# RWKV projection and preparation as one stage in another order, with r, k and v as sums of three rounded products

### What does this kernel compute?

```python
xx = pad(x, one token back)[:, :-1] - x
xr, xw, xk, xv, xa, xg = [x + xx * mix[i] for i in range(6)]
r = xr @ w_rkv[0];  k = xk @ w_rkv[1];  v = xv @ w_rkv[2]          # 512x1024 by 1024x1024 each
w = -softplus(-(w0 + tanh(xw @ w1) @ w2)) - 0.5;  decay = exp(-exp(w))
a = sigmoid(a0 + (xa @ a1) @ a2)                                    # inner width 64
g = sigmoid(xg @ g1) @ g2                                           # inner width 160
kk = (k * k_k) per head;  kk = kk / max(sqrt(sum(kk * kk)), 1e-12)  # 16 heads of 64
k = k * (1 + (a - 1) * k_a)
y = wkv7_scan(r, decay, k, v, -kk, kk * a)
bonus = sum(r * k * r_k per head) * v
```

### Which lines change?

`rwkv_front` takes the place of `rwkv_project` and `rwkv_prepare`. In one stage it does:

- The low-rank inputs come first, then r, k, w with the norms between, a, decay, g with the spreads between, the first half of v, four times bonus and transposed v, the second half of v, four more. There are seven banks for units and one, `psum_norm`, for the norms.
- r, k and v are split as in the attention projection. A half of a stream (4 units) is two half-products (`cut`) of 4 units x 4 steps x 3 products. Weights come in twelve quarters of 1 MB in three slots of 2 MB (two for the last four). A quarter lands in slices 0 to 3 of its slot, ACT casts it to slices 4 to 7, and DVE overwrites the raw quarter with the rest. The streams are split likewise, into buffers whose content is then no longer needed.
- The norms: ACT squares k times k_k into `square`; PE sums the squares of all heads into 16 rows with `head_ones`; one root, one clamp and one inverse over 16 rows; `head_spread` spreads each pair of heads back over 128 rows, and DVE multiplies k, k_k and the spread in one instruction. POOL keeps only a times kk, and copies four slices of the bonus from `product` to `bonus_T`.
- SP stores x before the parameters, loads the low-rank weights next, and stores v at the end.
- The tiles that are used in both types are made twice in one place (`big_rounded`).

The core of the diff:

```diff
+    c["head_ones"] = of_head.astype(np.float32)
...
-def rwkv_project(nc, m, r_T, k_T, value, logit, a_T, g_T, x_T, dx_T, mixes, weights):
+def rwkv_front(nc, m, r_T, k_T, value, logit, a_T, g_T, decay_T, kk_T, bonus_T, mix, weights, rounded):
...
+        units = [("w in", 0), ("a in", 0), ("g in", 0), ("g in", 1)]
+        units += [("r", f) for f in range(KD)] + [("k", f) for f in range(KD)]
+        units += [("w", n) for n in range(2 * NT)] + [("a", f) for f in range(KD)] + [("decay", f) for f in range(KD)]
...
+        slots = [weights[0][:], weights[1][:], product]
+        slot_of = [q % 3 if q < 8 else q % 2 for q in range(12)]
...
+        def quarter_freed(engine, q):
+            if q % 2 == 0:
+                engine.wait_ge(first_half_done, q // 2 + 1)
+            else:
+                engine.wait_ge(unit_done, at["rkv"[q // 4], 4 * (q % 4 // 2) + 3] + 1)
...
         def _(sp):
+            sp.dma_start(m.x_dram.rearrange("(t p) d -> p t d", p=P), m.stream[:]).then_inc(x_saved, 16)
             sp.dma_start(m.params[:], m.a["params"]).then_inc(params_loaded, 16)
...
+            load_quarter(0)
+            load_quarter(1)
...
+            sp.wait_ge(unit_done, at["g in", 1] + 1)
+            load_quarter(2)
...
+            for q in range(3, 12):
+                quarter_freed(sp, max(before for before in range(q) if slot_of[before] == slot_of[q]))
+                load_quarter(q)
+            sp.wait_ge(unit_taken_act, taken[at["v", 7]])
             sp.dma_start(m.v_dram.rearrange("(t p) d -> p t d", p=P), value[:]).then_inc(v_stored, 16)
             sp.wait_ge(v_stored, 16)
...
         def _(pool):
...
+            for f in range(KD):
+                pool.wait_ge(unit_taken_dve, taken[at["spread", f]])
+                pool.wait_ge(change_ready, f + 1)
+                nc.gpsimd.tensor_tensor(a_T[:, f, :], a_T[:, f, :], kk_T[:, f, :], ALU.mult).then_inc(kka_made, 1)
+            pool.wait_ge(unit_done, at["v", 7] + 1)
+            pool.wait_ge(unit_taken_dve, taken[at["bonus", 3]])
+            pool.tensor_copy(bonus_T[:, 0:4, :], product[:, 0:4, :]).then_inc(bonus_moved, 1)
...
         def _(pe):
...
+            def projected(s, half):
+                x_parts = (split_high[s], split_low[s])
+                for cut in range(2):
+                    q = 4 * s + 2 * half + cut
+                    slot = slots_rounded[slot_of[q]]
+                    w_parts = (slot[:, 4:8, :], slot[:, 0:4, :])
+                    pe.wait_ge(w_low_made, q + 1)
+                    if half == 0:
+                        pe.wait_ge(x_low_made, 2 * s + cut + 1)
+                    for f in range(4):
...
+                        for k in range(4):
+                            for i, j in ((0, 0), (0, 1), (1, 0)):
...
+                                mm = nc.tensor.matmul(bank[:], left, right, start=(cut == 0 and k == 0 and i + j == 0), stop=(cut == 1 and k == 3 and i == 1))
...
+            for i in range(2 * NT):
...
+                nc.tensor.matmul(bank[:], tanh_w[0:LORA_W + 1, t * P:(t + 1) * P], low_out[0:LORA_W + 1, 0, half * 512:(half + 1) * 512],
+                                 start=True, stop=True).then_inc(unit_done, 1)
+                pe.wait_ge(square_ready, i + 1)
+                mm = nc.tensor.matmul(psum_norm[heads, :], head_ones[:, i, :], square[:, i, :], start=(i == 0), stop=(i == KD - 1))
...
+                nc.tensor.matmul(bank[:], head_spread[:, f, :], norm, start=True, stop=True).then_inc(unit_done, 1)
+            projected(2, 0)
+            for f in range(4):
+                bonus_and_turn(f)
+            projected(2, 1)
+            for f in range(4, KD):
+                bonus_and_turn(f)
...
         def _(act):
...
+            for h in range(4):
+                if h == 1:
+                    cast_x(1, 0)
+                    cast_x(1, 1)
+                if h == 3:
+                    cast_x(2, 0)
+                    cast_x(2, 1)
+                if h < 3:
+                    cast_w(2 * h + 3)
+                for f in range(4):
+                    take("rk"[h // 2], 4 * (h % 2) + f)
+                if h < 2:
+                    cast_w(2 * h + 4)
+            cast_w(8)
+            act.wait_ge(one_less_set, 1)
+            for i in range(2 * NT):
+                nc.scalar.activation(square[:, i, :], k_T[:, i, :], ACT.Square, scale=par[:, PARAM["k_k"], i:i + 1]).then_inc(square_ready, 1)
+                take("w", i)
+                if i == 3:
+                    cast_w(9)
+            for f in range(KD):
+                take("a", f)
+                if f == 3:
+                    act.wait_ge(norm_summed, 1)
+                    nc.scalar.activation(norm, psum_norm[heads, :], ACT.Sqrt).then_inc(norm_ready, 1)
...
         def _(dve):
...
+            for tile, row in zip(lora_mix, (1, 4, 5)):
+                mix_stream(tile, row)
+            mix_stream(split_raw[0], 0)
...
+            dve.wait_ge(norm_ready, 1)
+            c.link(nc.vector.tensor_scalar(norm, norm, 1e-12, None, ALU.max))
+            nc.vector.reciprocal(norm, norm).then_inc(norm_inverted, 1)
             for f in range(KD):
...
+                keys(f)
+            low_w(10)
+            for f in range(2):
+                bonus(f)
+            low_w(11)
+            for f in range(2, KD):
+                bonus(f)
```

More of the change, by code:

```diff
@@ L1316, in sem @@
             return m.stage_semaphore(nc, name)
[L1318 to L1321, removed]
@@ L1337, in rwkv_project @@
-        block = ctx.enter_context(nc.Block())
+        v_T = inner
+        heads = slice(P - 32, P - 32 + 2 * PAIRS)
+        norm, head_spread = inner[heads, 3, :], inner[heads, 0:2, :].rearrange("p a (f n) -> p (a f) n", n=P)
+        product = logit[:].rearrange("p t (h n) -> p (t h) n", n=SEQ)
+        square = kk_T
+        low_in = value[:].rearrange("p t (h n) -> p (t h) n", n=SEQ)
+        low_out = value
+        lora_mix = [g_T, a_T, product]
+        split_raw = [mix, kk_T, mix]
+        split_high, split_low = [[rounded[name][:] for name in names] for names in (("gate", "up", "stream"), ("mix", "kk", "mix"))]
@@ new lines, in bonus_and_turn @@
+            def bonus_and_turn(f):
+                n = at["bonus", f]
+                bank = take_bank(n)
+                pe.wait_ge(product_ready, f + 1)
+                nc.tensor.matmul(bank[:], pair_ones[:], product[:, f, :], start=True, stop=True).then_inc(unit_done, 1)
+                n = at["turn", f]
+                bank = take_bank(n)
+                pe.wait_ge(unit_taken_act, taken[at["v", 4 * (f // 4) + 3]])
+                for t in range(NT):
+                    tr = nc.tensor.transpose(bank[:, t * P:(t + 1) * P], value[:, t, f * P:(f + 1) * P], m.ident[:])
+                tr.then_inc(unit_done, 1)
@@ L1427, in _, with take @@
+            def take(name, i):
+                n = at[name, i]
                 act.wait_ge(unit_done, n + 1)
-                src = banks[n % 4]
+                src = banks[n % TURNING]
                 if name in ("r", "k"):
@@ new lines, in _ @@
+            for f in range(KD):
+                take("decay", f)
+            for f in range(KD):
+                nc.scalar.activation(product[:, f, :], a_T[:, f, :], ACT.Identity, bias=one_less[:, f:f + 1],
+                                     scale=par[:, PARAM["k_a"], f:f + 1]).then_inc(change_ready, 1)
+                take("g", f)
+            for h in range(2):
+                if h == 0:
+                    cast_w(10)
+                for n in range(4):
+                    take("v", 4 * h + n)
+                if h == 0:
+                    take("turn", 0)
+                    take("turn", 1)
+                    cast_w(11)
+                    take("turn", 2)
+                    take("turn", 3)
@@ L1447, in _ @@
+            for f in range(4, KD):
+                take("turn", f)
         @block.vector
```

378 lines of the change are left out of this document (188 added, 190 removed).

### What does the profiler show before the change?

One profiled execution on the slowest core, in us unless ns is written; L12 is line 12 of the kernel. 1 busy time (PEld: TensorE's weight loads), 2 busy tenths in 40 slices (PEclk: granted clock), 3 DMA queues, 4 the chain that ended last, 5 costly groups with the idle time before them and its releaser, 6 DMA issues. The chain is left out here.

```text
span 2147.8 us, 34733 instructions
## 1 busy us (share of the span) xinstructions
PE 1784.3 (83%) x14340; PEld 1114.7 (52%) x14340; DVE 620.4 (29%) x1244; ACT 358.3 (17%) x656; POOL 318.6 (15%) x375
## 2 busy tenths in 40 slices
PE   7999886999998988079989579988779999989870
PEld 6776545555555544034433379953555555545440
DVE  4428532111111101431120967744321111101114
ACT  3115310000000000200004434430100000000002
POOL 0000011111111110200000342222111112111102
PEclk9999895999999999589999779997769999999995
DMA  7113116799999998232220011123367999999963
GB/s 256 40 44 153 60 49 266 300 396 417 417 418 417 418 417 362 102 128 70 77 83 3 0 25 27 34 94 137 145 238 307 399 417 417 417 417 417 418 286 139
DMA packets 112098, 495.48 MB, mean 231 GB/s; under 512 B 34377, under 2 KB 36809, under 8 KB 61634
## 3 DMA queue, kind: packets, MB, share of 16 engines
q1 hardware_dynamic: 99778, 476.37, 55.4%
q0 software_dynamic: 12160, 16.83, 2.2%
HBM read 485.78 MB, written 30.41 MB: 240 GB/s over the span
## 5 line engine op out<-in xcount | busy, mean ns | idle before, releaser
L557 PE MATMUL psum_gate_e<-w_gate,x_T_e 128*64 128x256 f32 x2432 | 297.8, 403 | 46.1 <-DMA w_gate<-in_moe_w_gate 46.0
L570 PE MATMUL psum_y_e<-w_down,u_T_e 128*64 128x512 f32 x1216 | 275.0, 596 | 29.3 <-issue 29.3
L557 PE MATMUL psum_up_e<-w_up,x_T_e 128*64 128x256 f32 x2432 | 274.8, 379 | 0.0
L557 PEld LDWEIGHTS psum_gate_e<-w_gate,x_T_e 128*64 128x64 f32 x2432 | 178.4, 145 | 146.5 <-DMA w_gate<-in_moe_w_gate 50.5
L557 PEld LDWEIGHTS psum_up_e<-w_up,x_T_e 128*64 128x64 f32 x2432 | 201.5, 137 | 87.4 <-issue 32.5
L509 POOL DMA_INDIRECT y_dram<-y_e,slot_rows x76 | 77.3, 1017 | 801.7 <-DVE y_e L693 788.2
L570 PEld LDWEIGHTS psum_y_e<-w_down,u_T_e 128*64 128x64 f32 x1216 | 92.2, 136 | 167.1 <-issue 165.7
L649 ACT COPY x_T_e<-psum_xT_e 128x512 f32<-128x512 f32 x76 | 44.6, 586 | 661.1 <-PE psum_xT_e L549 661.1
L690 DVE COPY u_T_e<-psum_uT_e 128x256 f32<-128x256 f32 x76 | 32.3, 425 | 383.2 <-PE psum_uT_e L563 383.2
L693 DVE COPY y_e<-psum_y_e 128x512 f32<-128x512 f32 x76 | 52.6, 692 | 268.1 <-PE psum_y_e L570 268.1
L687 DVE TENSOR_TENSOR u_e<-silu_e,psum_up_e 128x256 f32<-128x256 f32 x76 | 32.1, 422 | 260.6 <-PE psum_up_e L557 260.6
(11 more groups left out here) (292 smaller groups left out, 2312.2 us busy)
## 6 DMA issues: line engine op xcount, KB each, us to landing
w_gate<-in_moe_w_gate SPq DMA_DIRECT2D x64, 2048.0 KB, 27.6
w_up<-in_moe_w_up SPq DMA_DIRECT2D x64, 2048.0 KB, 30.7
w_down<-in_moe_w_down SPq DMA_DIRECT2D x64, 2048.0 KB, 25.7
w_rwkv<-in_odd_w_rkv SPq DMA_DIRECT2D x6, 2048.0 KB, 8.2
pair_c<-y_dram SPq DMA_DIRECT2D x8, 1024.0 KB, 7.9
w_gate<-in_even_w_in SPq DMA_DIRECT2D x6, 1024.0 KB, 6.3
w_up<-in_even_w_in SPq DMA_DIRECT2D x6, 1024.0 KB, 10.7
w_out<-in_even_w_out SPq DMA_DIRECT2D x1, 4096.0 KB, 18.1
```

Of the source, the lines that this page charges most:

```text
L557: mm = nc.tensor.matmul(bank[c * SLOTS:(c + 1) * SLOTS, 0:HALF], x_T[i][:, q, half * SLOTS:(half + 1) * SLOTS], w[:, k, c * HALF:(c + 1) * ...
L570: mm = nc.tensor.matmul(psum_y[i][c * SLOTS:(c + 1) * SLOTS, :], u_T[i][:, q, half * SLOTS:(half + 1) * SLOTS], w[:, k, c * 512:(c + 1) * ...
```

### How long did it take before?

| | us |
|---|---|
| runs | 2146.24, 2156.95, 2160.98 |
| median | 2156.95 |
| the profiled execution | 2149.62 |
| its span, first to last instruction | 2147.8 |

### What was expected?

PE was taken to bound the first stage but not the second. The new terms sum to 249.4 us against 321.7, 72.3 less, so the 2156.95 median becomes 2085; own range 2068 to 2100, with rival A's price 2064 to 2110.

### What happened to the run time?

New time over old: 0.9731, so faster.

The changed kernel takes 2094.19 us (median of 4 runs, 2092.11 to 2100.59), the kernel before beside it 2154.84. The ratio is 0.9731 [0.9709, 0.9754], so 60.6 us less by the medians; the two profiled executions, 2149.6 and 2093.0 us, differ by 56.6. The forecast was 72.3 less. About 12 us of the gain did not come by the medians, and 15.7 by the two profiled executions.

The account below looks back on a forecast made before the run.

Parts of the forecast that it names:

- Start: Before the joined stage's first product: 18.2 becomes 14.2 us, waiting for one mix and the low-rank weights; ends 13.4 and 17.1.
- tail: Stage end: SP's store of v after its last copy, with copy and barrier 8.7 us; ends 6.4 and 14.
- r, k, v: The three streams as rounded products 0.227 us apart: 169.2 becomes 130.8 us, with late weights costed at nothing.
- rivals A: Chains of ACT and DVE beside PE become the bound in places: 20 us more, 2105; chance 0.20.
- Rival B: In r, k, v PE's waits drop the granted clock, so rounded products run at half clock: 2202 us; chance 0.03.
- Rival C: In r, k, v the rounding brings nothing, three products take today's 0.858 us, only the order counts: 2119; chance 0.05.
- rival D: In r, k, v loads and products overlap to a distance of 0.13 us, saving another 56 us: 2029; chance 0.02.
- w with the norms, 7.1 becomes 19.7 us: Norm products stand between the w products: 16.2 us for eight pairs, 2.3 first wait, about 1.2 for a second cast.
- a, 7.1 us: The a products keep 7.1 us; ACT's square root and two table loads of 1.28 us cost PE nothing, no drain.
- decay, 7.1 us: Eight groups of four products, 0.89 us each, with DVE's clamp and reciprocal done beside them.
- g with the spreads, 25.4 us: Each spread adds another product of 1.06 us to g's turn: 16.9 becomes 25.4 us, eight turns of 3.17.
- Clears, 1.0 us: At the scan's start POOL clears 32 semaphores, not 17: 1.0 us for 15 more, ends 0 and 1.2.

Follow-up runs that it names:

- the fourth: The changed kernel with r, k and v as plain float32 products, without the casts and subtracts, in the new order; 2105.56 us, ratio 0.9774.
- first kernel: The changed kernel with the key squares made earlier on ACT, four of them ahead of the ninth cast, into the place of decay_T; 2074.07 us, ratio 0.9636.
- third kernel: The changed kernel with all eight g products first and the eight spreads after them, not by turns; 2105.11 us (profiled run 2078.57), ratio 0.9774.
- ninth kernel: The kernel before the change with 15 more, unused semaphores in the preparation, so POOL clears 32 and not 17; 2154.13 us, ratio 1.0002.
- fifth kernel: The changed kernel with the eight w products in a row and the eight norm products behind them; 2067.11 us, ratio 0.9613.
- second kernel: The first kernel with a wait of PE put back ahead of w, until ACT has cast the next weight quarter; 2099.25 us, ratio 0.9751.

### Why was the prediction right and where it was wrong?

The range of 2064 to 2110 around the forecast of 2085 held 2094.19, and the direction and the main terms were right. That the total came so near is partly luck: two misses of 20.1 and 8.6 us have opposite signs. By its steps:

- **Start, low-rank inputs, v with bonus and turns, tail:** each within 0.8 us of its term. The gap of 9.1 us is gone, and the store of v ends the stage, 7.0 us where 7.8 and the barrier stood.
- **r, k, v:** the clock stayed at 1.00 and no half-product waited for weights, so rivals A and B did not come about there. The distance of two products is 0.2325 us in r and k (384 products in 89.3 us) and 0.231 in v (192 in 44.4), not 0.227 as in attention: 2.1 and 0.8 us more. With them the term of rounding is 33.9 - 2.9 = 31.0 us, and the fourth against the first kernel measured 31.5. Rival C falls; rival D too. Rival B's pace had a weak source: over 14.0 to 14.9, where its two products stand 0.43 us apart, the granted clock is recorded as 1.00. The third kernel shows that pace at a recorded 0.50: there v's first products, from 1109.68 to 1110.96, start 0.43 us apart. The Trainium skill's 131 ns (TensorE: Matmul & The Clock Gate, "Back-to-back issue gap") doesn't agree with this stream either.
- **"w with the norms, 7.1 becomes 19.7 us":** this is the step that failed, and with it "a, 7.1 us" and "decay, 7.1 us". Its terms were right one by one: the wait 2.3 (measured 2.23), the pairs 16.2 (16.0 in the first kernel), the whole 19.7 (19.5 in the third, where the clock stayed). What was missing is what the wait does to the granted clock: I priced it at its length, and the clock then lay at 0.50 into "decay", 20.1 us more in three pieces. The trace of the kernel before had such a case, in the finish, where PE waits 4.33 us ahead of products over 16 rows:

```profile
1451.46 14.02 PE L2168 MATMUL psum_scale<-gn_root,head_spread 16*128 16x512 f32 x16 [4.33 <-DVE gn_root L2187]
```

  These sixteen take 14.0 us at a granted clock of 0.50, 0.88 us each, twice the 0.43 us of one of the two instructions of a float32 product in the earlier trace rows. Rival B named just this mechanism, a clock that falls because PE waits, but I looked for it only in r, k and v.
- **"g with the spreads, 25.4 us":** mis-sized by 8.6 us. I added a product's length for each spread; it measured nothing, since the spread ran beside the product over 32 rows. The Trainium skill (TensorE: Matmul & The Clock Gate, "The mechanism") says that products in different strips of 32 rows overlap, with starts about 4 ns apart; the trace agrees, with starts 0.01 us or less apart. This error hid nearly half of the other.
- **a:** the table loads cost their 1.28 us and no drain. In the profile after, one load starts at 1089.36 and the square root behind it at 1090.65, another at 1091.26 and the next sigmoid at 1092.56. PE waited for nothing there.
- **Clears, 1.0 us:** measured 0.95, and 0.9 in the ninth kernel.
- **The range of the forecast itself, 2068 to 2100:** the upper end follows from the ends it names. The lower doesn't: start 0.8, tail 2.3, clears 1.0 and 7 us between runs are 11 us, which is 2074. The first and fifth kernels, at 2074 and 2067, show what the order gives when the clock stays.
- **Other stages:** the prediction called itself wrong if a later stage moved by over 3 us, and the scan did, by 7. Of that 0.95 is the clears; about 4 us on the mean of eight profiles are real and unexplained, the rest differs between executions.

Together: 72.3 forecast, less 12.2 in the stage (+20.1, +2.1 and -8.6 are the large ones), less some 4 in the scan, leaves 56; the profiled executions have 56.6, the medians 60.6. That these agree to a microsecond is partly chance: in the profiled pair the scan had 6.1 us more beside the clears, the stage started 2.7 us later, and the unchanged rest was 5.4 us shorter.

What stays open: why these rounded products stand 0.2325 us apart, why the same 2.23 us wait kept the clock in one profiled execution and lost it in another (and, by their times and mean clocks, in seven more), from what length on a wait loses it, and what slows groups of products in the scan.

### What carries over to other kernels?

A wait on PE may cost more than its length, so look at what follows it: here it was a run of products with few rows or columns, and the low clock behind a wait of 2.23 us cost another 20 us. Cover such a wait with products that don't depend on it (here the eight of w, one loop moved, some 26 us by the traces). Wide products aren't free of it either: the first ones behind a long wait are slow too (at most 1221 ns where 592 is usual), but they had the clock back soon: at the start of the changed stage products over 128 rows ran at 0.50 over 931 to 935 and at 0.97 over 935 to 940. Products over few rows go beside others in another strip of rows, not one after another, and a delayed gain should be looked for in the granted clock before it is looked for in the waits.

### What did the runs show of the hardware?

- The granted clock can stay low while PE is busy. It stayed at 0.50 through 41 us of products over 65 and 64 rows or into 16 columns (1054.7 to 1095.4), after a wait of 2.23 us (the change), and through 44 us (1054.6 to 1099.1) after one of 4.92 (the second kernel, whose four runs all have its time). It came back about 4 us into the products over 128 rows and 128 columns of "decay": 0.50 over 1097 to 1099, 0.99 over 1099 to 1104. With no wait the same narrow products kept it at 1.00 (the first and fifth kernels).
- Waits of 0.43, 1.07, 1.08 and 1.70 us left it at 1.00 before the same kinds of product. One of 2.23 us left it in the third kernel's profiled execution and not in the change's.
- Sixteen instructions over 16 rows in the kernel before ran 14.0 us at 0.50 behind a wait of 4.33 us.
- Fifteen instructions of products over 16 rows, with no wait in or ahead of them, let it fall: from 1098.75 on in the third kernel, 1.00 until 1101, 0.76 until 1102.5 and 0.50 behind.
- A float32 product over rows 96 to 111 costs nothing beside one over rows 0 to 31: a turn of g takes 2.11 us with it and without it, and the spreads by themselves take 9.9 us.
